# Modulated tokens to columns: the full values of every second block made on VectorE

### What does this kernel compute?

```python
for i in range(DEPTH):                       # DEPTH = 2
    sh1, sc1, gt1, sh2, sc2, gt2 = ada_mods(c, w_ada[i], b_ada[i])
    h_lat = modulate(rms_norm(x, g_mix_pre[i]), sh1, sc1)
    h_ctx = modulate(rms_norm(ctx, g_mix_pre[i]), csh1, csc1)
    ...                                      # i = 0: pool mixer, i = 1: attention
    x = x + gt1 * rms_norm(y_lat, g_mix_post[i])
    m_lat = sq_relu_mlp(modulate(rms_norm(x, g_mlp_pre[i]), sh2, sc2), w_mlp_in[i], w_mlp_out[i])
    ...                                      # the same for ctx in the first layer
```

### What was edited?

Blocks 0 and 2 of each call stay as they were. For blocks 1 and 3 VectorE makes the full values from PSUM in two `tensor_scalar` operations of 128x256, and ScalarE rounds them in one copy of 128x512 from SBUF. The bank of such a block is marked free by VectorE's operation. VectorE's order in a call becomes: full 1, low 0, full 3, low 1, low 2, low 3.

```diff
 # TensorE, to_cols
-                freed[bk] = ("cols_hi", key, b)
+                freed[bk] = ("cols_full" if b % 2 else "cols_hi", key, b)
 # ScalarE, to_cols
             for b in range(KT // 2):
+                if b % 2:
+                    w.wait_ge(*at("cols_full", key, b))
+                    act(hi_cols[:, 2 * b:2 * b + 2, :], full[:, 2 * b:2 * b + 2, :], ACT.Copy).then_inc(*mark("cols_hi", key, b))
+                    continue
                 w.wait_ge(*at("cols_turned", key, b))
 ...
 # VectorE, to_cols
-            for b in range(KT // 2):
+            layer, scale, shift, n = COLS_MODS[key]
+
+            def scaled(b):
+                w.wait_ge(*at("cols_turned", key, b))
+                w.wait_ge(*at("mod_cols", layer, shift + shift // 2))
+                w.wait_ge(*at("pre_scale", layer, scale, 1))
+                for k in (2 * b, 2 * b + 1):
+                    step = e.tensor_scalar(full[:, k, :], bank(COLS_BANK[key] + b)[:, k % 2 * SEQ:(k % 2 + 1) * SEQ],
+                                           mod_cols[:, layer, scale, k, n:n + 1], mod_cols[:, layer, shift, k, n:n + 1], mult, add)
+                step.then_inc(*mark("cols_full", key, b))
+
+            def low(b):
                 w.wait_ge(*at("cols_hi", key, b))
                 h, l, f = (x[:, 2 * b:2 * b + 2, :] for x in (hi_cols, lo_cols, full))
                 e.tensor_tensor(l, f, h.bitcast(F32), subtract).then_inc(*mark("cols", key, b))
+
+            scaled(1)
+            low(0)
+            scaled(3)
+            for b in range(1, KT // 2):
+                low(b)
```

More of the change, by code:

```diff
@@ L85 @@
     "scalar_forgetting": ("forget_cols", "forget_steps"),
-    "vector_preparation": ("cond_steps", "cond_split", "sel_rows", "a_row", "h_scaled", "h_rows", "bias_rows", "mod_cols", "pre_scale", "gate_gain", "pooled_y", "diag_r", "diag", "diff_lo", "ple_lo", "ple_mixed"),
+    "vector_preparation": ("cond_steps", "cond_split", "sel_rows", "a_row", "h_scaled", "h_rows", "bias_rows", "mod_cols", "pre_scale", "gate_gain", "cols_full", "pooled_y", "diag_r", "diag", "diff_lo", "ple_lo", "ple_mixed"),
     "vector_layer1": ("rope_scaled", "rotate_swap", "rotate_cos", "rotated", "k1_rotated", "k1_ctx", "q1_rotated", "score1_top", "recip1"),
@@ L374, in _build @@
                  (1, 4): ("mod_turned", 1, 1), (1, 2): ("mod_turned", 1, 3), (1, 5): ("mod_turned", 1, 4)}
+    COLS_BANK = {"mlp0.0": 4, "mlp0.1": 0, "attn1.0": 4, "attn1.1": 4, "mlp1": 4}
+    COLS_MODS = {"mlp0.0": (0, 3, 2, 0), "mlp0.1": (0, 3, 2, 1), "attn1.0": (1, 1, 0, 0), "attn1.1": (1, 1, 0, 1), "mlp1": (1, 3, 2, 0)}
     def hidden_parts(q):
@@ L1251, in to_cols @@
             for b in range(KT // 2):
+                if b % 2:
+                    w.wait_ge(*at("cols_full", key, b))
+                    act(hi_cols[:, 2 * b:2 * b + 2, :], full[:, 2 * b:2 * b + 2, :], ACT.Copy).then_inc(*mark("cols_hi", key, b))
+                    continue
                 w.wait_ge(*at("cols_turned", key, b))
-                src = bank(to_cols_bank[key] + b).rearrange("p (k n) -> p k n", k=2)
+                src = bank(COLS_BANK[key] + b).rearrange("p (k n) -> p k n", k=2)
                 for dst in (full, hi_cols):
@@ L1258, in to_cols @@
                 step.then_inc(*mark("cols_hi", key, b))
-        to_cols_bank = {"mlp0.0": 4, "mlp0.1": 0, "attn1.0": 4, "attn1.1": 4, "mlp1": 4}
         def turn_tile(key, gain, first_bank, t, *ready):
```

### What does the profiler show before the change?

How to read it: one execution, slowest core, us unless ns; L and a number is a source line. 1 busy time by engine, 2 the same in 40 slices (tenths; PEclk the granted TensorE clock), 3 DMA queues, 4 the chain that set the end, 5 groups by cost and what they waited for, 6 DMA issues and landing times.

```text
span 2429.9 us, 30540 instructions
## 1 busy us (share of the span) xinstructions
PE 2247.3 (92%) x12760; PEld 1895.2 (78%) x12760; DVE 1351.1 (56%) x1866; ACT 1137.8 (47%) x1667; POOL 130.9 (5%) x246
## 2 busy tenths in 40 slices
PE   5668999999778999989999999999988999989998
PEld 1246878777656998879988977998877998878987
DVE  4464453544354645576556665645575655566554
ACT  5245442433454534446445455544545544545443
POOL 1010000000200000000002000000300000000000
PEclk7788999999889999989999989999999999989999
DMA  8742452544232555625656502655533555625553
GB/s 313 174 159 93 137 184 91 187 136 142 72 112 70 158 189 173 210 74 174 191 191 192 183 34 74 190 191 173 197 123 106 184 183 175 208 92 156 190 186 110
DMA packets 222995, 375.18 MB, mean 154 GB/s; under 512 B 6962, under 2 KB 145498, under 8 KB 222730
## 3 DMA queue, kind: packets, MB, share of 16 engines
q1 hardware_dynamic: 216970, 354.56, 44.6%
q0 software_dynamic: 5888, 18.67, 2.9%
HBM read 370.03 MB, written 3.15 MB: 154 GB/s over the span
## 4 chain that ended last, share of the span: by engine, by line
PE 59%; DVE 5%; ACT 3%; issue 1%; POOL 0%; DVEq 0%; POOLq 0%; ACTq 0%
PE psum L466 58%; DVE raw_split L1724 1%; DVE work L2021 1%; PE psum L540 0%; ACT hi L1201 0%; ACT work L1459 0%; ACT square_out L1459 0%; PE psum L1119 0%; ACT hcols_split L1274 0%; DVE work L2080 0%; DVE square_out L2021 0%; ACT square_out L1222 0%; ACT work L1649 0%; DVE work L2082 0%; PE psum L897 0%
## 5 line engine op out<-in xcount | busy, mean ns | idle before, releaser
L1724 DVE TENSOR_TENSOR raw_split<-raw,hi 128x2048 fp32r<-128x2048 f32 x337 | 766.8, 2291 | 473.1 <-ACT hi L1201 472.6
L1201 ACT ACTIVATE hi<-raw 128x2048 fp32r<-128x2048 f32 x337 | 638.9, 1913 | 395.9 <-PE psum L466 255.7
L466 PE MATMUL psum<-hcols_split,hi 128*128 128x256 f32 (+1 forms) x4128 | 812.7, 297 | 2.8 <-DVE hcols_split L1762 2.8
L466 PEld LDWEIGHTS psum<-hcols_split,hi 128*128 128x128 f32 x4128 | 662.5, 192 | 28.9 <-issue 3.8
L466 PE MATMUL psum<-hcols_split,raw_split 128*128 128x256 f32 (+1 forms) x2064 | 611.3, 296 | 0.0
L466 PE MATMUL psum<-hi,work_split 128*128 128x512 f32 x1856 | 576.7, 390 | 0.0
L466 PEld LDWEIGHTS psum<-hi,work_split 128*128 128x128 f32 x1856 | 348.5, 188 | 71.7
L466 PEld LDWEIGHTS psum<-hcols_split,raw_split 128*128 128x128 f32 x2064 | 396.1, 192 | 9.5
L466 PE MATMUL psum<-raw_split,work_split 128*128 128x512 f32 x928 | 361.2, 389 | 0.0
L466 PE MATMUL psum<-hi,hcols_split 128*128 128x512 f32 (+1 forms) x1024 | 314.4, 385 | 21.5 <-DVE raw_split L1724 7.7
L466 PEld LDWEIGHTS psum<-hi,hcols_split 128*128 128x128 f32 x1024 | 191.8, 191 | 63.9 <-issue 16.7
(11 more groups left out here) (297 smaller groups left out, 1520.8 us busy)
## 6 DMA issues: line engine op xcount, KB each, us to landing
raw<-in_mlp_w SPq DMA_DIRECT2D x128, 1024.0 KB, 5.4
raw<-in_w_ada SPq DMA_DIRECT2D x48, 1024.0 KB, 5.4
raw<-in_w_mlp_in SPq DMA_DIRECT2D x32, 1024.0 KB, 5.6
raw<-in_w_mlp_out SPq DMA_DIRECT2D x32, 1024.0 KB, 5.1
raw<-in_da_w_in SPq DMA_DIRECT2D x24, 1024.0 KB, 5.4
raw<-in_ple_gate_w SPq DMA_DIRECT2D x16, 1024.0 KB, 5.0
raw<-in_fox_w_in SPq DMA_DIRECT2D x12, 1024.0 KB, 6.6
raw<-in_nsa_w_in SPq DMA_DIRECT2D x10, 1024.0 KB, 5.3
```

Of the source, the lines that this page charges most:

```text
L466: return e.matmul(out_, lhs, rhs, start=start, stop=stop, skip_group_check=True)
L1201: act(hi[c % HI_SLOTS][:, :], raw[c % RAW_SLOTS][:, :], ACT.Copy).then_inc(*mark("chunk_hi", c))
L1724: e.tensor_tensor(twin(r), r, h.bitcast(F32), subtract).then_inc(*mark("chunk_lo", c))
```

### How long did it take before?

| what | value |
|---|---|
| median of three runs | 2429.96 us (2427.72 to 2430.51) |
| profiled execution, its own time / its span | 2431.68 us / 2429.9 us |
| granted TensorE clock, mean | 0.957 |
| busy PE / PEld / DVE / ACT | 2247.3 / 1895.2 / 1351.1 / 1137.8 us |
| 184 to 202 us (`mlp0.0`): busy PE / DVE / ACT, clock | 12.79 / 6.23 / 13.46 us, 0.77 |
| 780 to 797 us (`mlp1`): busy PE / DVE / ACT, clock | 12.50 / 6.89 / 10.36 us, 0.80 |

### Faster or slower?

The kernel needs nearly the same time, 0.32% less.

The kernel took 2422.11 us (median of 6 runs, 2420.48 to 2424.12) against 2430.24 us beside it (2427.72 to 2431.15): a ratio of 0.9968, 95% interval 0.9955 to 0.998, so 8.1 us less, faster by 0.3%. The profiled execution took 2422.59 us, its span is 2420.8 us at a mean clock of 0.957.

A forecast was written before the change was run, and what follows sets the result against it. Where the change acts, the prediction took ScalarE's hand-over of transposed tokens as the bound, with TensorE waiting. Gains of 2.2, 2.6, 2.2 and 0.9 us summed to 7.9 us, giving 2422 us, range 2417.5 to 2426.5.

The forecast's parts named there:

- ScalarE saves 2.3 us a call: All five calls: ScalarE saves about 1.2 us on every second block, four operations giving way to one over 128x512.
- Context's transposes of the first MLP earlier by 2.2 us: First MLP, main tokens' call: last block starts about 1.6 us earlier, the context's transposes some 2.2 us earlier.
- Idle time in the attention layer less by 2.2 us: First attention call: ScalarE's queue ahead of the context's residual shortens; 2.2 us of TensorE's 4.53 us idle time come back.
- Second MLP, 0.9 us: Second MLP's call: TensorE's last block had waited 1.05 us; 0.9 us are gained.
- the other side: VectorE's low part of block 1 stands behind block 3's scaling; each of five calls could lose about 1 us, giving 2435 us.
- the feared cost: If block 1 is late by more than the end gains, each of five calls loses about 1 us; slower had chance 0.04.
- VectorE's scaling at 0.4 us each: VectorE's two new scalings of 128x256: 0.4 us each, a little over half the subtraction of 128x512.
- Gate products 2.6 us sooner: First MLP, context's call: with banks 1 and 3 freed by VectorE, four gate products run nearly back to back, 2.6 us.

### Why was the prediction right, and where it was not?

The forecast was 2422 us, and 2422.11 us was measured. The main cause is the one it named: ScalarE's part of handing over a call's four blocks became shorter, and at a few places TensorE stood waiting for that. The medians differ by 8.1 us. In the two traces 7.8 us came off between the first MLP's transposes and the second MLP's first ReLU: 6.6 us at those places and 1.2 us in products behind one of them, which ran at a higher clock. Forecast were 7.9 us, all at those places. With only ScalarE's rounding merged and all scaling left on ScalarE, the kernel took 2427.93 us, 3.5 us less than the 2431.46 us beside it, and in its trace 3.2 us came off between the same two points: under half. So more than half of the gain needs the scaling moved to VectorE. That the sum came out so close is luck: the places gave 1.3 us less than forecast, and the clock, which the forecast did not count, gave 1.2 us.

- **ScalarE saves 2.3 us a call: too much in four of the five calls.** Before, it went from its first scaling to the next weight chunk in 7.2 us; after, in the first attention call, in 5.7 us (620.81 to 626.50), so 1.5 us less. It stood 0.81 us waiting for VectorE's full values of block 1, which can be rounded only when VectorE has made them. In the main tokens' call of the first MLP it saved 1.6 us, in the second MLP's 0.9 us. This is the step that failed in three terms:

```profile
620.81 1.02 ACT L1265 ACTIVATE work<-psum,small 128x256 f32<-128x256 f32 x2 [2.97 <-PE psum L470]
621.73 1.02 ACT L1265 ACTIVATE hcols_split<-psum,small 128x256 fp32r<-128x256 f32 x2
623.55 0.63 ACT L1258 ACTIVATE hcols_split<-work 128x512 fp32r<-128x512 f32 x1 [0.81 <-DVE work L1772]
...
626.50 1.90 ACT L1205 ACTIVATE hi<-raw 128x2048 fp32r<-128x2048 f32 x1
```

  Only in the context's call of the first MLP did ScalarE not wait, and there it saved 2.5 us from its first scaling to its last rounding (7.4 us before, 4.9 us after). Its transposes ran at a granted clock of 1.00, 30 of them in 3.6 us. In the four calls with a wait the clock over them was 0.54 to 0.67 and they took 5.2 to 6.4 us, so blocks 1 and 3 reached VectorE later. No run set this apart from the rest.

- **Context's transposes of the first MLP earlier by 2.2 us:** 1.8 us. **Idle time in the attention layer less by 2.2 us:** 1.7 us. The wait fell by 2.0 us, from 4.53 to 2.52 us, of which 0.3 us had been lost within the first attention call. That this wait hangs on ScalarE's queue held: with the change in the first attention call alone it fell to 3.07 us, and 2.1 us came off, and with the change in the first MLP's context call alone it stayed at 4.52 us.
- **Second MLP, 0.9 us:** 0.3 us. The forecast counted the wait at the last block and not a new one at the second, which it had only as the way to the other side. VectorE subtracts block 1 after it has scaled block 3, and that waits for the last transposes: TensorE stood 1.18 us. With block 1 subtracted first, the second MLP's second block did not wait and that call won 1.0 us more. So the feared cost was real, but smaller than the gain in both MLP calls where it showed.
- **VectorE's scaling at 0.4 us each:** 538 ns, two in 0.99 us as they overlap. The estimate took half the columns for a little over half the time. By the Trainium skill (VectorE: DVE Perf Modes, "The TRN2 errata — SBUF-src ops pay a fixed extra latency per instruction") the time of an operation is a fixed part plus columns; an estimate from its row for PSUM is (120 + 256) / 0.96 = 392 ns for these 256 columns, and the trace's 538 ns decides. That a part of the time does not shrink with the columns, the trace agrees: one line of VectorE in the kernel before (L1926, between SBUF tiles) took 424 ns for 128x256 and 691 ns for 128x512. What makes up the rest of the 538 ns was not tried.
- **Gate products 2.6 us sooner:** 2.8 us, but for another reason than given. The forecast had VectorE's early release of banks 1 and 3 let them run back to back. With those banks released by ScalarE's rounding, as before the change, the way from the context's transposes to its first product was 8.24 us against 8.38 us, and the kernel took 2422.42 us. ScalarE's shorter queue does it alone.
- **What the forecast left out: TensorE's clock, 1.2 us.** Before, the granted clock was 0.50, its lower level of 1.2 GHz, from 209.3 to 219.5 us, after TensorE had waited between gate products; after the change only from 210.7 to 214.1 us. The products behind, which are bound by TensorE, ran at the full level sooner. The other runs are in line: over 205 to 230 us the granted clock was 0.80 where the gate products waited as before (the kernel before, and the change in the first attention call alone), 0.86 with the change in the context's call alone or with only the rounding merged, and 0.93 with the change in all calls, also with VectorE's order or the banks' mark altered. The Trainium skill (TensorE: Matmul & The Clock Gate, "What's actually happening") has the clock at half or full level by how busy the engine has been of late; the trace agrees on the two levels, with granted values of 0.50 and 1.00 in these stretches. Why the clock still fell at 210.7 us after the change, where TensorE had been busy for all of 207 to 211 us, no run here shows, and none set the clock apart from the waits.

What stays open: in the profiled pair another 3.2 us came off behind the second MLP's first ReLU and 1.9 us were lost ahead of the first changed instruction, in code that is the same. Together they make 1.3 of the 9.1 us between the two spans, and what sets them was not tried.

### What carries over to other kernels?

Work moved off a queue is worth what shortens at the points where the bottleneck engine waits for that queue, and that has to be read place by place: here the five calls gave 1.8, 2.8, 0 (though 1.7 further on), 0 and 0.3 us. Count the new hand-overs too: the engine relieved here waited 0.81 us for its helper, and the helper's in-order program put a ready subtraction behind a scaling that was not ready; with the subtraction put first, the second MLP's call won 1.0 us more and the second attention call 0.6 us. A wait removed early can also change how long the next stage runs at the lower clock: 10.2 us before, 3.4 us after the change, and still 6.8 us with the change in one call alone. So gains of neighbouring calls need not add up.

### What did the runs show of the hardware?

The granted clock moved the time at one place outside the change by 5.7 us, where the change won 7.8 us inside. In the sparse attention of the fourth layer, which no edit touches, the kernel before ran 18 us at 0.56 (1412 to 1430 us) and the kernel after its counterpart at 1.00 (1404 to 1418 us). Windows of both, before first:

```profile
1412.00:1430.00 18.00, 18.00 (x65) 13.85 (x64) 10.03 (x54) 9.54 (x37) 0.00 (x0) 0.56 0.00 0
```

```profile
1404.00:1418.00 14.00, 12.25 (x70) 8.89 (x70) 11.77 (x70) 11.38 (x47) 0.00 (x0) 1.00 0.00 0
```

The same matmuls stood 5.5 us apart in the two traces ahead of this stretch (1407.61 before, 1402.11 after) and 11.2 us apart behind it (1431.26 and 1420.08). Later 3 us were lost again. Here such differences outside the change left only 1.3 us between the spans, but one pair of spans could misjudge an 8 us change by several us; the difference between matched instructions of two traces does not carry them, and medians of several runs carry less.
